# A transformer block on one core: a new opening for the modulation, and four changes of order

**Trace summary.** How to read it: one execution, slowest core, us unless ns; L and a number is a source line. 1 busy time by engine, 2 the same in 40 slices (tenths; PEclk the granted TensorE clock), 3 DMA queues, 4 the chain that set the end, 5 groups by cost and what they waited for, 6 DMA issues and landing times.

```text
span 1646.8 us, 24330 instructions
## 1 busy us (share of the span) xinstructions
PE 1600.9 (97%) x8784; PEld 1407.7 (85%) x8784; DVE 1349.8 (82%) x2642; ACT 763.4 (46%) x1316; POOL 786.5 (48%) x440
## 2 busy tenths in 40 slices
PE   6999999999999999999999999999999999999998
PEld 4678787787999998999999899999999888888886
DVE  7448576874978788999998698888879889888887
ACT  3365656534543444666765333333333334333334
POOL 0233333344467566566676355555545655333331
PEclk9999999999999999999999999999999999999999
DMA  8333435132343433688889999999989999999992
GB/s 332 128 128 116 167 115 179 64 141 90 117 150 125 155 117 116 215 321 315 323 338 406 387 385 364 358 348 352 362 318 352 355 398 400 393 363 379 373 358 95
DMA packets 141677, 432.19 MB, mean 262 GB/s; under 512 B 13584, under 2 KB 58640, under 8 KB 135696
## 3 DMA queue, kind: packets, MB, share of 16 engines
q1 hardware_dynamic: 88592, 265.61, 43.8%
q0 software_dynamic: 41472, 151.01, 24.3%
q10 hardware_dynamic: 11520, 14.42, 2.4%
HBM read 389.31 MB, written 41.68 MB: 262 GB/s over the span
## 4 chain that ended last, share of the span: by engine, by line
PE 63%; DVE 27%; DMA 4%; issue 4%; POOL 2%; ACT 1%; SPq 0%; DVEq 0%; ACTq 0%
PE bank L1020 29%; PE bank L722 11%; PE bank L964 10%; PE bank L903 5%; DVE rows L1648 4%; DVE hot_j L1774 3%; DVE hot_i L1766 3%; DMA u_raw<-euT 2%; DVE hot_j L1769 2%; DMA rows<-ev,idx 2%; DVE arena L1726 1%; DVE slots L1659 1%; DVE arena L1684 1%; DVE arena L1676 1%; PE bank L800 1%
## 5 line engine op out<-in xcount | busy, mean ns | idle before, releaser
L964 PE MATMUL bank<-h_split,u_split 128*128 128x352 f32 x3072 | 518.1, 325 | 8.3 <-DVE u_split L1642 6.6
L964 PEld LDWEIGHTS bank<-h_split,u_split 128*128 128x128 f32 x3072 | 496.4, 189 | 16.3 <-DVE u_split L1642 7.7
L1020 PE MATMUL bank<-v_late,a_late 128*128 128x512 f32 x1440 | 326.7, 389 | 2.7 <-DVE a_late L1820 2.7
L1020 PEld LDWEIGHTS bank<-v_late,a_late 128*128 128x128 f32 x1440 | 270.3, 188 | 58.9 <-issue 2.9
L622 POOL DMA_INDIRECT rows<-ev,idx x128 | 179.5, 1402 | 218.4 <-DVE row_sum L1757 192.2
L622 POOL DMA_INDIRECT rows<-eu,idx x128 | 185.8, 1452 | 147.1 <-DVE dots L1648 121.9
L605 POOL TENSOR_TENSOR u_split<-u_raw,u_split 128x1024 fp32r<-128x1024 f32 x72 | 173.7, 2416 | 168.6 <-ACT u_split L1228 168.5
L595 POOL TENSOR_TENSOR block_split<-arena,block_split 128x1024 fp32r<-128x1024 f32 x48 | 120.9, 2520 | 261.9 <-ACT block_split L1084 261.9
L1020 PE MATMUL bank<-v_split,a_split 128*128 128x512 f32 x864 | 204.0, 389 | 0.3
L1020 PEld LDWEIGHTS bank<-v_split,a_split 128*128 128x128 f32 x864 | 160.9, 188 | 30.9 <-issue 0.9
L1757 DVE SCALAR_TENSOR_TENSOR row_sum<-rows,agate,row_sum 128x1024 f32<-128x1024 f32 x127 | 162.6, 1280 | 7.2 <-DMA rows<-ev,idx 3.3
(11 more groups left out here) (277 smaller groups left out, 2371.2 us busy)
## 6 DMA issues: line engine op xcount, KB each, us to landing
u_raw<-euT SPq DMA_DIRECT2D x128, 512.0 KB, 8.3
v_raw<-ev SPq DMA_DIRECT2D x128, 512.0 KB, 7.2
arena<-w_blocks SPq DMA_DIRECT2D x50, 512.0 KB, 3.7
arena<-w_ada SPq DMA_DIRECT2D x12, 2048.0 KB, 8.6
gates_scratch<-stage SPq DMA_DIRECT2D x24, 1024.0 KB, 12.6
gates<-gates_scratch SPq DMA_DIRECT2D x32, 768.0 KB, 10.5
gelu_scratch<-gelus ACTq DMA_DIRECT2D x80, 176.0 KB, 3.9
gelus<-gelu_scratch SPq DMA_DIRECT2D x80, 176.0 KB, 8.7
```

Of the source, the lines that this page charges most:

```text
L964: last = pe.matmul(ps[6 + b][:, 0:TE], us[:, b, wp, k * P:(k + 1) * P], hs[:, xp, k, 0:TE], start=(k == 0 and q == 0), stop=(k == DC - 1 a ...
L1020: last = pe.matmul(ps[2 * t + f][:], a[:, ap, t * P:(t + 1) * P], v[:, vp, f * 512:(f + 1) * 512], start=(first and q == 0), stop=True, sk ...
```

**Starting point.**

| what | value |
|---|---|
| time, median of 3 | 1646.28 us (1644.84 to 1649.08) |
| the profiled execution: its time, its span | 1649.01 us, 1646.8 us |
| TensorE busy (matmul) | 1600.9 us, 97% |
| VectorE busy | 1349.8 us, 82% |
| ScalarE busy | 763.4 us, 46% |
| GpSimd busy | 786.5 us, 48% |
| moved by DMA | 432.19 MB, mean 262 GB/s |
| chain that ended last | TensorE 63%, VectorE 27%, DMA 4%, issue 4%, GpSimd 2%, ScalarE 1% |

**Computes.**

```python
D_MODEL, SEQ = 1024, 512

mod = silu(c) @ w_ada + b_ada                    # (1, 6 * 1024)
shift1, scale1, gate1, shift2, scale2, gate2 = split(mod, 6)
h = rmsnorm(x, norm1_g) * (1 + scale1) + shift1  # (1, 512, 1024)
qa, ka, va, qb, kb, vb, ga, gb = split(h @ w_in)
ya = sliding_window_attention(rope(qa), rope(ka), va, sinks) @ w_up_swa
yb = stick_breaking_attention(qb, kb, vb) @ w_up_sb
x = x + gate1 * ((sigmoid(ga) * ya + sigmoid(gb) * yb) @ w_out)

h2 = rmsnorm(x, norm2_g) * (1 + scale2) + shift2
qry = h2 @ w_query                               # 8 heads, 2 halves of 128
top_s, top_i = top_k(qry @ sub_keys, 16)         # per half, of 128 keys
best, flat = top_k(all sums of the two halves' 16, 16)
experts, g = 128 * top_i[0][flat // 16] + top_i[1][flat % 16], softmax(best)
act = gelu(h2 . expert_u[experts]) * g           # 16384 experts
x = x + gate2 * (act . expert_v[experts])
return rmsnorm(x, final_g)
```

**Modification.** The first four modulation pieces are loaded in halves (the last in quarters), and each piece's chunks are shared: TensorE multiplies some columns directly into the bank of the sums, VectorE sums the others. The row product is gone. TensorE runs matmuls without a use of their result ahead of and behind this (`keep_awake`). The squares are added in pairs on GpSimd, which also multiplies the norm into `h`; VectorE makes the high part of `h` by a maximum instead of a copy. One gate block moves to the last half-turn, behind its attention outputs. In the last head GpSimd's two multiplications of the picks are done by VectorE, and one split of `u` goes the other way. The sums of gathered rows are spread over one turn less, and value and gate loads are asked for in another order. Cut to its core:

```diff
-ACC_F = 38
+ACC_F = 35
...
+FIRST_SLOT = (2, 1, 0, 3)
+FIRST_PARTS = (((0, 4), (4, 8)),) * 3 + (((0, 2), (2, 4), (4, 6), (6, 8)),)
+FIRST_PE = ((0, 1, 2, 3),) * 3 + ((0, 1, 4, 7),)
+V_FIRST = (1,)
+GL_FIRST = (0, 1)
...
-        [("gate", 9), ("gate", 10), ("gate", 11), ("gate", 12)],
-        [("gate", 13), ("gate", 14), ("gate", 15)]]
+        [("gate", 9), ("gate", 10), ("gate", 11)],
+        [("gate", 12), ("gate", 13), ("gate", 14), ("gate", 15)]]
...
-        return max(0, ACC_F * (i - ACC_FROM) // (NF - ACC_FROM))
+        return max(0, ACC_F * min(i - ACC_FROM, NF - 1 - ACC_FROM) // (NF - 1 - ACC_FROM))
...
-            for n, s in enumerate((2, 1, 0, 3)):
-                sp.dma_start(ring[:, s, :], w_ada[n]).then_inc(ring_in[s], 16)
-            sp.wait_ge(ring_free[2], 1 + FREE)
+            for n, s in enumerate(FIRST_SLOT):
+                for j, (k0, k1) in enumerate(FIRST_PARTS[n]):
+                    sp.dma_start(ring[:, s, k0 * T:k1 * T], w_ada[n][:, k0 * T:k1 * T]).then_inc(mod_in[n][j], 16)
+            sp.wait_ge(mod_summed, 1)
...
-            for i in range(GT):
-                if i == GT - 1:
-                    sp.wait_ge(g_out[1], 16 * (PIECES * 3 - 1))
-                gate_load(i)
-                if EARLY + RING + BESIDE + PIECES + i < STASHED + RING:
-                    u_load(EARLY + RING + BESIDE + PIECES + i)
+            gate_load(0)
+            for c in range(EARLY + RING + BESIDE + PIECES, STASHED + RING):
+                u_load(c)
+            sp.wait_ge(g_out[1], 16 * (PIECES * 3 - 1))
+            v_asked = 2
             for e in range(RING):
...
                     u_load(STASHED + RING + i)
-                if i + RING < NK:
-                    v_load(i + RING)
+                while v_asked < min(NK, i + 3 + i // 4, i + RING + 1):
+                    v_load(v_asked)
...
+            for j in range(DC // 2):
+                pool.wait_ge(sq_ready, 2 * j + 2)
+                nc.gpsimd.tensor_tensor(h[:, 2 * j, :], h[:, 2 * j, :], h[:, 2 * j + 1, :], ALU.add).then_inc(sq_paired, 1)
+            pool.wait_ge(spread_out, 1)
+            for k in range(DC):
+                nc.gpsimd.tensor_tensor(h[:, k, :], x[:, k, :], spread_rows, ALU.mult).then_inc(norm_part, 1)
+            pool.wait_ge(w_split, 1)
+            for t in range(1, len(BLOCKS)):
...
-            for c in range(PER_HEAD * HEADS + 2, POOL_U):
+            for c in range(PER_HEAD * HEADS + 2, POOL_U + 1):
                 u_low(c)
-            for c in range(2):
-                index_pick(HEADS - 1, c)
 
...
         def _(pe):
+            def keep_awake(count, columns=T):
+
+                for _ in range(count):
+                    pe.matmul(ps[5][:, 0:columns], ident, cst[:, 0:columns], start=True, stop=True)
...
+                for t in range(TT):
+                    last = pe.matmul(ps[7][:, t:t + 1], h[:, 2 * j, t * P:(t + 1) * P], ones[:, 0:1], start=(j == 0 and t == 0),
+                                     stop=(j == DC // 2 - 1), skip_group_check=True)
+                last.then_inc(sq_summed, 2)
+
             def spread(n):
 
                 pe.wait_ge(diag_ready, n)
...
+            def first_direct(n, chunks):
...
+                        if k0 <= k < k1:
+                            pe.wait_ge(mod_in[n][j], 16)
+                    for m in range(4):
+                        last = pe.matmul(ps[6][:, 4 * n + m:4 * n + m + 1], ring[:, FIRST_SLOT[n], k * T + m * P:k * T + (m + 1) * P], cact[:, k:k + 1],
+                                         start=(n == 0 and k == 0 and m == 0), stop=False, skip_group_check=True)
+
+            def first_sum(n):
+
+                pe.wait_ge(mod_part, n + 1)
...
                 for m in range(4):
-                    last = pe.matmul(bank[:, bass.ds(col + m, 1)], adap[:, b, m * P:(m + 1) * P], ones[:, 0:1], start=(m == 0), stop=True, skip_group_check=True)
-                last.then_inc(ada_summed, 1)
-
-            rms_sum(0, squares1)
-            ada_sum(0, 0, ps[6], 0)
+                    last = pe.matmul(ps[6][:, 4 * n + m:4 * n + m + 1], adap[:, n % 2, m * P:(m + 1) * P], ones[:, 0:1], start=False, stop=True,
+                                     skip_group_check=True)
+                last.then_inc(mod_summed, 1)
...
+
+            pe.wait_ge(smalls_in, 48)
+            keep_awake(6)
+            pair_sum(0)
             pe.wait_ge(row_ready, 1)
-            pe.wait_ge(ring_in[0], 16)
-            for k in range(DC):
-                if k == DC - 2:
-                    spread(1)
-                    ada_sum(1, 1, ps[6], 4)
-                last = pe.matmul(ps[4][0:1, :], cact[:, k:k + 1], ring[:, 0, k * 512:(k + 1) * 512], start=(k == 0), stop=(k == DC - 1))
-            last.then_inc(ada_row_done, 1)
-            pe.wait_ge(row_ready, 2)
-            for m in range(4):
-                last = pe.matmul(ps[6][:, 8 + m:9 + m], arow[0:1, m * P:(m + 1) * P], ones[0:1, 0:1], start=True, stop=True, skip_group_check=True)
-            last.then_inc(ada_row_done, 1)
-            ada_sum(2, 0, ps[6], 12)
+            first_direct(0, (0, 1, 2, 3))
+            for j in range(1, DC // 2):
+                pair_sum(j)
+            first_direct(1, (0, 1, 2, 3))
+            spread(1)
+            first_sum(0)
+            first_direct(2, (0, 1, 2, 3))
+            first_sum(1)
+            first_direct(3, (0, 1))
+            first_sum(2)
+            first_direct(3, (4, 7))
+            first_sum(3)
+            keep_awake(3, 256)
+            pe.wait_ge(masks_ready, 1)
+            for _ in range(8):
+                pe.matmul(ps[5][:, 0:P], all_r, from_r, start=True, stop=True)
 
...
+                    if n == HEADS - 1 and k == len(FILL[n]) - 1:
+                        pair_outputs(i)
...
-            pe.wait_ge(gate_kept, 2 * DC)
             for t in range(UNIT0, len(BLOCKS)):
                 kind, m = BLOCKS[t]
                 pe.wait_ge(w_split, t + 1)
+                if t == UNIT0 + 1:
+                    pe.wait_ge(gate_kept, 2 * DC)
                 if kind == "out":
...
             sa.wait_ge(x_in, 16)
-            squares(0, squares1)
+            squares(0, h)
             root(1)
             sa.wait_ge(angle_ready, 2)
             act_(sinT, sinT, ACT.Sin).then_inc(trig_ready, 1)
             act_(cosT, cosT, ACT.Sin).then_inc(trig_ready, 1)
+            sa.wait_ge(rstd_ready, 1)
+            act_(spread_rows, ps[SPREAD_BANK[0]][:], ACT.Copy).then_inc(spread_out, 1)
             block_high(0)
+            sa.wait_ge(mod_ready, 1)
+            modulate(0, mul1, 0, [0])
             block_high(1)
-            sa.wait_ge(ada_row_done, 1)
-            act_(arow[0:1, :], ps[4][0:1, :], ACT.Copy).then_inc(row_ready, 1)
-            sa.wait_ge(mod_ready, 1)
-            modulate(0, mul1, 0)
+            modulate(0, mul1, 0, range(1, DC))
...
 
+            def first_product(n):
+
+                b = n % 2
+                if n >= 2:
+                    ve.wait_ge(mod_summed, n - 1)
+                chunks = [k for k in range(DC) if k not in FIRST_PE[n]]
+                w = ring[:, FIRST_SLOT[n], :].rearrange("p (k n) -> p k n", k=DC)
+                for k in chunks:
+                    for j, (k0, k1) in enumerate(FIRST_PARTS[n]):
+                        if k0 <= k < k1:
+                            ve.wait_ge(mod_in[n][j], 16)
+                    if k == chunks[0]:
+                        ins = nv.tensor_scalar(adap[:, b, :], w[:, k, :], cact[:, k:k + 1], None, ALU.mult)
+                    else:
+                        ins = nv.scalar_tensor_tensor(adap[:, b, :], w[:, k, :], cact[:, k:k + 1], adap[:, b, :], ALU.mult, ALU.add)
+                    if k < chunks[-1]:
+                        step(ins)
+                ins.then_inc(mod_part, 1)
+
             def ada_product(n, slot, b, loads, between=lambda: None):
 
...
-            ada_product(0, 2, 0, 1)
-            ada_product(1, 1, 1, 1)
+            first_product(0)
             inv_rms(1)
-            ada_product(2, 3, 0, 1)
-
-            def normed(k):
-
-                ve.wait_ge(x_in, 16)
-                ve.wait_ge(rstd_ready, 1)
-                nv.tensor_tensor(h[:, k, :], x[:, k, :], ps[SPREAD_BANK[0]][:], ALU.mult).then_inc(norm_part, 1)
-
-            def first_low(t):
-
-                ve.wait_ge(w_hi, t + 1)
-                nv.tensor_tensor(ws[:, t, 1, :], wraw[:, t, :], ws[:, t, 0, :].bitcast(F32), ALU.subtract).then_inc(w_split, 1)
-
-            first_low(0)
-            normed(0)
-            first_low(1)
-            ve.wait_ge(ada_row_done, 1)
+            for n in range(1, 4):
+                first_product(n)
+            ve.wait_ge(mod_summed, 4)
             ve.sem_inc(ring_free[0], 1)
-            ve.wait_ge(ada_summed, 3)
-            ve.wait_ge(ada_row_done, 2)
             step(nv.tensor_tensor(mod[:, 0:16], ps[6][:, 0:16], sml[:, S_B:S_B + 16], ALU.add))
```

(93 more changed lines are left out.)

**Outcome.** Change in run time: +0.66%.

The changed kernel took 1657.29 us (median of five runs, 1655.64 to 1660.5) against 1646.97 us for the kernel before beside it: a ratio of 1.0066, 95% interval 1.0051 to 1.0081. It is slower by 10.3 us, where 1631 us was forecast.

A forecast was written before the change was run, and what follows sets the result against it. TensorE was taken to bound the kernel, busy 1600.9 of 1646.8 us. Gains of 8.6 + 1 + 2.9 + 2.7 + 2 = 17.2 us, of which 15 were kept, gave 1631 us, range 1624 to 1639.

The forecast's parts named there:

- a first projection matmul near 37 us: Opening: with one chunk each on VectorE and TensorE after the last landing, this matmul runs near 37 us, gaining 8.6 us.
- the high part of the first weight block: Opening: the block is in by 33.13 us and its high part takes 1.06 us more, ready by about 34.2 us.
- the last column sums: Opening: TensorE's column sums after the last VectorE pass were put at 1.0 us.
- GpSimd's norm has slack: First projection chunks: the norm, moved from VectorE to GpSimd, has some ten microseconds of slack there.
- The rounds of the first two blocks: Chunks after the first: VectorE loses a pass of 0.68 us each, rounding grows by about 0.27; 1 us gained.
- The joints: Places between phases where TensorE idles: gains of 2.9 us, 2.7 us and 2 us were forecast.
- Hiding the wait for the split attention outputs: After the last attention outputs: one more gate block there hides TensorE's 2.9 us wait.
- Emptying the last turn of row sums: At the first late value chunk: the emptied turn removes TensorE's 2.7 us wait.
- the splits of `u`: TensorE's waits for VectorE's splits of `u`: 2 us gained of 6.6 us, since VectorE also gains the last pick multiplications.
- The strongest way to a slower kernel: Mixed chunks: fewer value loads asked ahead cost each of 48 chunks 0.4 us, 19 us in all, giving about 1650 us.

**Why the prediction was wrong.**

**The main cause: TensorE's thin matmuls in the new opening.** The prediction took 1631 us from a first projection matmul near 37 us, 8.6 us earlier than before, on the step that only one chunk on VectorE and one on TensorE would follow the last landing. That step failed: the first projection matmul came 12.4 us later than before. It priced the last chunk and not the queue ahead of it. Each of the 16 chunks given to TensorE is four products with one moving column, eight records, and the queue also holds the sums of squares and the column sums in program order: 152 thin records from 20.1 us on, 32.1 us by the chain, 0.21 us each. The matrices were in by 31.7 us, the last sum came at 54.1, and the first projection matmul at 58.0 us in place of 45.6. With TensorE's direct products left out the kernel took 1646.71 us in place of 1657.29, and with only the four changes of order, on the old opening, 1642.9 us against 1647.28 for the kernel before. So the opening is the whole loss and more: two kernels that differ in it alone are 14.4 us apart.

A premise failed beside it, hidden behind the queue. The forecast had the high part of the first weight block ready at 34.2 us. But the changed kernel asks for that block only after TensorE's first column sum, at 35.3 us in place of 23.8, and the high part was ready at 39.6.

**With the clock at half, the thin matmuls cost about twice as much.** The prediction put the last column sums, 8 records, at 1.0 us, and said nothing of the clock; in the changed kernel they took 1.72 us. The kernel before shows both: 8 such records took 1.71 us at 26.8 us and 0.79 at 37.7. In the changed kernel the granted clock fell from 1.00 to 0.50 at about 20 us, after 4.4 us in which TensorE ran nothing but one-column matmuls, busy all the time, and 32 records went from 3.57 to 6.83 us. The Trainium skill, "TensorE: Matmul & The Clock Gate", section "What's actually happening", has the clock set by how busy the array has been of late. Here a row that reads as busy throughout went with a falling clock. At the speed of the 32 records at the full clock, the 152 would take about 17 us, an estimate from those two rows; the clock would then make about half of the queue. With 15 matmuls of 256 columns added between the thin ones the clock stayed at 0.50 for most of the opening and the kernel took 1668.1 us; in the one stretch of it at 1.00, 8 records took 0.89 us, and 1.50 at 0.50. The share of the clock is thus read from durations and wasn't isolated by a run.

**GpSimd's norm has slack: right only for GpSimd.** On GpSimd the norm was forecast to have some ten microseconds of slack. It wasn't late, but what it does to VectorE was left out. A pass of VectorE over a chunk takes 0.75 us alone and 1.65 us beside GpSimd. The Trainium skill, "SBUF — State Buffer", section "Who interferes with whom", says that a VectorE instruction with two SBUF inputs contends with a GpSimd instruction that reads SBUF; these passes are of that kind, and the trace agrees. A pass with one tensor input was slowed too: its first over the last piece took 0.49 us with the norm cut short and 1.07 us beside it. Cutting the norm to 8 of 512 columns bought nothing in the changed kernel (1657.32 us) and 7.35 us where the direct products were out (1646.71 to 1639.36 us). Even then the first projection matmul came at 40.8 us, 4 us after the forecast 37: VectorE ended its passes over the matrices at 34.9 us, where the forecast works out to 32.7, and the column sums and the wait for them took 2.1 us for 1.0. The late passes may stem in part from further ahead: in the changed kernel, beside GpSimd's adding of the squares, four VectorE passes on the angles took 1.45 to 1.65 us in place of 0.43 to 0.69, and its first pass over the modulation began at 21.6 us in place of 17.7. What that is worth wasn't isolated by a run.

**The rounds of the first two blocks.** A gain of 1 us was forecast since the norming left VectorE. Later rounds do take about 1.33 us, start to start; but the second took 3.4 us, as the high part of `h`, now a maximum, lasted 2.72 us beside GpSimd's split of the second weight block, which the change moved there from VectorE, and 0.68 us otherwise. From the first matmul to the next projection block it is 17.0 us after 16.3 before: no gain.

**The joints.** Hiding the wait for the split attention outputs was right: the 2.9 us wait is gone, and the lag behind the kernel before fell from 13.1 to 9.7 us across that joint, 3.4 us. That is not the wait alone. A new wait of 1.0 us for VectorE came up shortly ahead of it, at 310 us, and in the kernel before the granted clock had been 0.50 behind the old wait, from 307.7 to 310.0 us, where it is 1.00 now. Emptying the last turn of row sums was forecast at 2.7 us and gave nothing in the changed kernel: the sums of gathered rows, and their wait for a gathered row (1.31 us), moved one turn earlier, and a 3.1 us wait for the split of that chunk's activations took the place of the old one; the lag grew from 10.4 to 12.0 us there. With the old opening and the same new orders that wait was 1.0 us. For the splits of `u`, 2 us were forecast; TensorE's waits for them from VectorE and GpSimd together went from 7.2 to 6.5 us. The four changes of order, alone on the old opening, were worth 4.4 us together, where 7.6 were forecast.

**The strongest way to a slower kernel** named the wrong place. Fewer value loads in advance were to cost 0.4 us per chunk where scores and values mix, 19 us in all. From the first mixed chunk to the last of the scores, at 1309.6 us, the lag went from 10.5 to 10.4 us, so that nothing was lost there.

**What to carry to other kernels.**

When part of a sum moves to TensorE as matmuls with one moving column, price the whole queue in program order, at the duration that the trace shows for such matmuls at the lower clock, and not just the last of them. An engine that takes over work can slow its neighbour: before elementwise work goes to GpSimd, look at what VectorE runs in that stretch. Here its passes with two SBUF inputs went from 0.75 to 1.65 us, and those with one were slowed as well. A second chain can stay hidden until the first is gone, so take both away, one at a time and together, before the price of either is believed.

**What was not expected of the hardware.**

TensorE's granted clock fell to 0.50 while its rows read busy for all of 20.2 to 24.8 us (4.60 of 4.60 us). Fifteen 128x256 matmuls between the thin ones didn't keep it up: 0.50 in the windows from 20 to 40 us.

The clock's row isn't to be taken alone. In the opening of the kernel before it reads 1.00, yet the chain has 64 one-column records at 0.216 us each, as at 0.50 in the changed kernel:

```profile
12.96 13.81 PE bank L668 x64
```

```profile
12.90:20.00 7.10, 7.04 (x33) 7.04 (x34) 6.75 (x17) 4.53 (x8) 0.00 (x0) 1.00 1.00 429
20.00:27.00 7.00, 7.00 (x34) 7.00 (x34) 6.57 (x10) 1.12 (x4) 0.00 (x0) 1.00 1.01 433
```

In the changed kernel the weight loads of the first matmuls without a use come 0.85 us apart up to 12.7 us and 0.43 from 13.4 us on, with the row at 1.00 throughout. Durations told more there.

The maximum that makes the high part of `h` took 2.72 us in place of 0.68 beside one GpSimd pass of 2.75 us.
